# Output projection in two pairs of banks, with the samples' tile ahead of the prompt's last half and token halves of 256 and 320

## The chip, the cores and the metric

One core of a Trainium2 chip runs the whole program. The metric is device time in microseconds (us), the median of several runs. The engines named below are TensorE (PE; PEld is its weight load), VectorE (DVE), ScalarE (ACT), GpSimd (POOL) and SyncE (SP, which here issues nearly all transfers). Each engine works through its own instruction list in order; semaphores are the only order between engines.

## The reference, cut to what matters

The kernel computes one decoder layer for 512 prompt tokens and 64 sample tokens (8 samples of 8), 576 columns in all. The first half is attention and a convolution, whose results are concatenated. The change is in what follows:

```
mix = jnp.concatenate([attn, c], axis=-1) @ w_out     # 1024 -> 1024
x = x + _rmsnorm(mix, g_post_mix)
h = _rmsnorm(x, g_pre_ffn)
u = h @ w_up                                          # 1024 -> 2 * 2816
u_ext = jnp.concatenate([ffn_hist, u], axis=1)
u = _causal_dwconv(u_ext, w_ffn_dw, b_ffn_dw)         # width 3
gate, val = jnp.split(u, 2, axis=-1)
f = (jax.nn.silu(gate) * val) @ w_down
x = x + _rmsnorm(f, g_post_ffn)
```

Everything is float32. The products of `w_up` and `w_down` are computed from operands that are split into a high and a low part.

## The kernel before

The tokens are five tiles: tiles 0 to 3 are 128 prompt tokens each, tile 4 is the 64 sample tokens. PSUM has eight banks of 128x512: Z0, Z1, SC0, SC1 (scores), TB0, TB1 (transposes), OB (attention output) and SM.

**The end of the attention.** Sample b is handled in round b of eight; in each, TensorE multiplies probabilities with eight pages of values (`weigh(b, u)`), and other work is put between the pages (`fill(b, u)`). `sum_rows` gives the denominators, VectorE's `norm_out(b)` divides, TensorE's `turn_out(b)` transposes the result through a bank and ScalarE's `put_out(b)` copies it to `oT`. When all eight are there, VectorE makes four copies from `oT` into `mixT` (semaphore `mix_put`, line 1802), and only then can the samples' tile be mixed.

**The output projection.** `mix_half(t, nh, part)` multiplies tile t with half nh (512 columns) of `w_out`, in two parts; it is written to bank Z0 or Z1 by nh, for every tile. Tile 4 is written as two partial sums of 64 rows, which VectorE adds. For every tile ScalarE's `mix_squares` and VectorE's `mix_rows` compute the norm, scale by the gain g_post (line 1683), add to x and square again; ScalarE's `row_root` and VectorE's `scale_rows` give the second norm; TensorE's `h2_tile` transposes the scaled tile through TB0 and TB1; VectorE's `put_h2` multiplies by the gain on the way out; ScalarE's `h2_upper` and GpSimd's `rest_h2` split it into `h2hi` and `h2lo` (semaphore `h2_put`, two per tile). Because all tiles share Z0 and Z1, a tile waits until the one before has left its bank (`t1_put`).

**The up-projection.** It runs over 22 feature blocks f. For each, `up_group(f, n)` is 24 matmuls into one bank: n // 2 is the half of the tokens (288 columns each), n % 2 is gate or value. Weights are split by ScalarE (`split_up`: `wuhi`) and GpSimd (`rest_up`: `wulo`, semaphore `wu_lo`). ScalarE copies each group out (`put_up`), VectorE convolves and multiplies. The first two blocks are in a written-out order, since the late tiles are still on their way: halves with tiles 0 to 2 first.

The order around the change is written out by hand, one list for each engine. On TensorE, tile 0 is mixed in round 6, tiles 1 and 2 in round 7, with the transposes of the convolution's history (`turn_history`, which waits for `histF`) between them, then tile 3 with `turn_out(7)` in the middle, `h2_tile(2)`, `up_group(0, 0)` and `(0, 1)`, the wait for `mix_put`, tile 4, `h2_tile(3)`, `up_group(1, 0)` and `(1, 1)`, `h2_tile(4)`, and from there the second halves of blocks 0 and 1 and all other blocks. At the end the down-projection uses `y_banks`; its samples' partial sums lie in SC0.

Of the kernel before, what the change touches and what calls it, by code (L numbers as in the profile page):

```python
# [21 lines left out]
ALU = mybir.AluOpType  # L22
ACT = mybir.ActivationFunctionType
# [5 lines left out]
P = 128  # L29
# [47 lines left out]
def tok(t):  # L77
    return P if t < 4 else TS
# [14 lines left out]
def build_layer(nc, a):  # L93
    ctx = ExitStack()
    with ctx:
# [182 lines left out]
        XO = (4, 0, 1, 2, 3)  # L278
        TILES = [(what, i) for i in range(4) for what in "vk"] + [("q", i) for i in range(4)]
# [196 lines left out]
        bank8 = [OB, SM, TB0, TB1, SC0, SC1, Z0, Z1]  # L476
# [4 lines left out]
        def _(pe):  # L481
# [283 lines left out]
            def mix_half(t, nh, part):  # L765
                m = tok(t)
                if part == 0 and t:
                    pe.wait_ge(s["t1_put"], 2 * (t - 1) + nh + 1)
                if t == 4:
                    for e in range(2):  # L770
                        k = 2 * part + e
                        for x in range(2):
                            ins = pe.matmul(Z[nh][64 * x:64 * x + 64, :], mixT[:, 4 * x + k, TP_:TOK],
                                            wo[:, 4 * x + k, nh * TP_:(nh + 1) * TP_], start=(k == 0), stop=(k == 3))
                    if part:
                        ins.then_inc(s["mo_done"], 1)
                    return
                for k in range(4 * part, 4 * part + 4):
                    ins = pe.matmul(Z[nh][0:m, :], mixT[:, k, t * P:t * P + m],  # L779
                                    wo[:, k, nh * TP_:(nh + 1) * TP_], start=(k == 0), stop=(k == KC - 1))  # L780
                if part:
                    ins.then_inc(s["mo_done"], 1)
# [11 lines left out]
            def h2_tile(t):  # L794
                m = tok(t)
                pe.wait_ge(s["h2_ready"], t + 1)
                if t == 0:
                    pe.wait_ge(s["hf_put"], 2)
                for j in range(2):
                    if t:  # L800
                        pe.wait_ge(s["h2_raw"], 2 * t + j - 1)
# [108 lines left out]
            mix_half(3, 0, 0)  # L910
            mix_half(3, 0, 1)
            turn_out(NB - 1)
            mix_half(3, 1, 0)
            mix_half(3, 1, 1)
            pe.wait_ge(s["ot_put"], NB)
            h2_tile(2)

            def up_group(f, n):
                half, u = n // 2, n % 2
                if f >= 2:  # L920
                    pe.wait_ge(s["ux_put"], 4 * (f - 2) + n + 1)
                for k in range(KC):
                    for j, (w, x) in enumerate(((wuhi[f % 2], h2hi), (wuhi[f % 2], h2lo), (wulo[f % 2], h2hi))):
                        ins = pe.matmul(bank8[4 * (f % 2) + n][:, 0:HALF], w[:, k, u * P:(u + 1) * P],  # L924
                                        x[:, k, half * HALF:(half + 1) * HALF], start=(k == 0 and j == 0),
                                        stop=(k == KC - 1 and j == 2))
# [113 lines left out]
        def _(act):  # L1040
# [72 lines left out]
            def put_out(b):  # L1113
                act.wait_ge(s["ot_done"], b + 1)
                act.activation(oT[:, b, :], TB0[:, 0:P], ACT.Copy).then_inc(s["ot_put"], 1)
# [109 lines left out]
            def mix_squares(t):  # L1225
                m = tok(t)
                for nh in range(2):
                    if t < 4:
                        act.wait_ge(s["mo_done"], 2 * t + nh + 1)
# [4 lines left out]
                    src = Z[nh][:, :] if t < 4 else m4[0:m, nh * TP_:(nh + 1) * TP_]  # L1234
                    act.activation(t1[0:m, t % 3, nh * TP_:(nh + 1) * TP_], src, ACT.Square,
                                   accum_out=ss2[0:m, 2 * t + nh:2 * t + nh + 1]).then_inc(s["mo_sq"], 1)
                act.wait_ge(s["mo_sum"], t + 1)
                act.activation(r2[0:m, t:t + 1], r2[0:m, t:t + 1], ACT.Sqrt, bias=epsr[0:m], scale=1.0 / D).then_inc(s["mo_rt"], 1)

            def row_root(t):  # L1240
                m = tok(t)
                act.wait_ge(s["x1_sq"], t + 1)
                act.activation(r3[0:m, t:t + 1], ss3[0:m, t:t + 1], ACT.Sqrt, bias=epsr[0:m], scale=1.0 / D).then_inc(s["x1_rt"], 1)

            def h2_upper(t):
                for j in range(2):
                    n = 2 * t + j
# [150 lines left out]

            def put_up(f, half):
# [3 lines left out]
                for u in range(2):  # L1403
# [3 lines left out]
                    if half == 0:  # L1407
                        ins = act.activation(ux[:, f % 2, u, 2:2 + HALF], bk[:, 0:HALF], ACT.Copy)
                    else:
                        r = TP_ - HALF  # L1410
                        act.activation(ux[:, f % 2, u, 2 + HALF:2 + TP_], bk[:, 0:r], ACT.Copy)
                        ins = act.activation(ux[:, f % 2, u, 2 + TP_:UXW].rearrange("p (b x) -> p b x", b=NB)[:, :, 2:UXS],  # L1412
                                             bk[:, r:HALF].rearrange("p (b t) -> p b t", b=NB), ACT.Copy)
# [57 lines left out]
        def _(dve):  # L1471
# [193 lines left out]
            def mix_rows(t):  # L1665
                m = tok(t)
                if t == 4:
                    for nh in range(2):
                        cols = slice(nh * TP_, (nh + 1) * TP_)
                        dve.wait_ge(s["mo_done"], 2 * t + nh + 1)  # L1670
                        mo.then(dve.tensor_copy(upperM[0:m, :], Z[nh][64:64 + m, :]))
                        dve.tensor_tensor(m4[0:m, cols], Z[nh][0:m, :], upperM[0:m, :], ALU.add).then_inc(s["m4_put"], 1)
                        dve.wait_ge(s["m4_put"], nh + 1)
                dve.wait_ge(s["mo_sq"], 2 * t + 2)
                dve.tensor_tensor(r2[0:m, t:t + 1], ss2[0:m, 2 * t:2 * t + 1], ss2[0:m, 2 * t + 1:2 * t + 2], ALU.add).then_inc(s["mo_sum"], 1)
                dve.wait_ge(s["mo_rt"], t + 1)
# [3 lines left out]
                for nh in range(2):  # L1680
                    cols = slice(nh * TP_, (nh + 1) * TP_)
                    src = Z[nh][:, :] if t < 4 else m4[0:m, cols]
                    dve.scalar_tensor_tensor(t1[0:m, t % 3, cols], src, r2[0:m, t:t + 1],  # L1683
                                             gPost[0:m, cols], ALU.mult, ALU.mult).then_inc(s["t1_put"], 1)
                if t == 0:
# [3 lines left out]
                dve.wait_ge(s["t1_put"], 2 * t + 2)  # L1689
                dve.tensor_tensor(x1[t][0:m, :], x1[t][0:m, :], t1[0:m, t % 3, :], ALU.add).then_inc(s["x1_ready"], 1)  # L1690
                dve.wait_ge(s["x1_ready"], t + 1)
# [3 lines left out]
            def scale_rows(t):  # L1695
                m = tok(t)
                dve.wait_ge(s["x1_rt"], t + 1)
# [3 lines left out]
            def put_h2(t):  # L1701
                m = tok(t)
                for j in range(2):
                    n = 2 * t + j
# [86 lines left out]
            mix_rows(2)  # L1791
            scale_rows(2)
            norm_out(NB - 1)
            put_h2(1)
# [92 lines left out]
        def _(pool):  # L1887
# [59 lines left out]
            def rest_h2(t):  # L1947
                m = tok(t)
                for j in range(2):
                    n = 2 * t + j  # L1950
# [15 lines left out]
            rest_up(1)  # L1966
            rest_h2(3)
            rest_h2(4)
# [107 lines left out]
```

## Time and profile before

| what | value |
|---|---|
| median of 3 runs | 1016.22 us (1012.92 to 1019.4) |
| profiled execution | 1014.6 us, of which the span of instructions is 1012.8 us |
| mean granted clock of TensorE | 0.962 |
| busy share of the span: PE, PEld, DVE, ACT, POOL | 91%, 70%, 63%, 44%, 44% |

Times in the rows are us from the start of the span. Round 7 starts at about 481 us, the output projection of tile 1 at 490.91 us, the up-projection at 552.94 us, the down-projection at 856.86 us. A granted clock of 1.00 is 2.4 GHz, 0.50 is 1.2 GHz.

### The profile page before, as it was taken

What the parts mean: (1) busy time and instruction counts of PE and PEld (TensorE: products, weight loads), DVE (VectorE), ACT (ScalarE), POOL (GpSimd) and SP (SyncE); (2) the same over time, 40 slices, a digit from 0 to 9 for tenths busy, and PEclk for the clock granted to TensorE, in tenths of its full rate; (3) what the DMA queues carried; (4) which work ended last, traced back from release to release, by engine and by line L of the source; (5) the groups of instructions that cost most, each with busy time, mean ns of one, the idle gap of its engine ahead of it and who ended that gap; (6) DMA issues with size and microseconds to landing.
All of it is one profiled execution on the core that took longest, in us unless ns stands there. A gap on an engine that the chain in (4) does not pass through costs nothing.

```text
span 1012.8 us, 19639 instructions
## 1 busy us (share of the span) xinstructions
PE 926.6 (91%) x7520; PEld 706.0 (70%) x7520; DVE 638.3 (63%) x949; ACT 443.6 (44%) x893; POOL 446.8 (44%) x401
## 2 busy tenths in 40 slices
PE   5897999999988688889898789999999999999996
PEld 4554765555555455555455589999999999788884
DVE  4668785655558539662226468888888889424225
ACT  4464777777766336432312233333333332234333
POOL 1333768686845134300003345555555554333441
PEclk9998999999999799799899989999999999999998
DMA  9995999999998968995943112222222221222222
GB/s 344 346 402 187 377 362 380 379 387 355 363 334 314 331 209 265 356 339 189 271 125 98 42 43 84 83 84 84 84 84 84 84 84 42 83 83 84 83 79 93
DMA packets 134599, 205.06 MB, mean 202 GB/s; under 512 B 10097, under 2 KB 55154, under 8 KB 134080
## 3 DMA queue, kind: packets, MB, share of 16 engines
q1 hardware_dynamic: 134027, 202.69, 57.8%
q8 instruction: 59, 0.97, 0.4%
q10 hardware_dynamic: 479, 1.13, 0.3%
q14 instruction: 34, 0.28, 0.1%
HBM read 198.46 MB, written 5.68 MB: 202 GB/s over the span
## 4 chain that ended last, share of the span: by engine, by line
PE 68%; ACT 8%; POOL 6%; DVE 6%; issue 4%; DMA 4%; SPq 4%; POOLq 0%; ACTq 0%; DVEq 0%
PE tp L924 7%; PE z L924 6%; PE sc L924 6%; PE z L779 6%; POOL conv L1912 4%; PE z L649 4%; PE ob L924 4%; PE sc L551 4%; PE sm L924 3%; PE ob L613 3%; PE tp L955 3%; PE z L955 3%; PE ob L955 3%; PE z L636 2%; PE z L761 2%
## 5 line engine op out<-in xcount | busy, mean ns | idle before, releaser
L1912 POOL TENSOR_TENSOR conv<-conv,prod 128x576 f32<-128x576 f32 x120 | 170.5, 1421 | 101.4 <-ACT prod L1156 86.1
L1502 DVE STREAM_TRANSPOSE kT<-kN 128x2048 f32<-128x2048 f32 x64 | 146.0, 2298 | 53.6 <-DMA kN<-in_cache_k 39.9
L1155 ACT ACTIVATE prod<-glu,consts 128x512 f32<-128x512 f32 x124 | 89.2, 719 | 54.0 <-POOL conv L1912 43.7
L1958 POOL TENSOR_TENSOR wulo<-wu,wuhi 128x2048 fp32r<-128x2048 f32 x22 | 102.5, 4661 | 12.8 <-ACT wuhi L1223 12.8
L1976 POOL TENSOR_TENSOR wdlo<-wd,wdhi 128x1024 fp32r<-128x1024 f32 x22 | 58.7, 2670 | 83.4 <-ACT wdhi L1429 83.4
L649 PE MATMUL z<-hT,wz 128*128 128x512 f32 x192 | 85.4, 598 | 0.0
L1842 DVE TENSOR_TENSOR cvo<-cvo,sg 128x576 f32<-128x576 f32 x22 | 85.0, 3861 | 0.0
L551 PE MATMUL sc<-kT,qS 128*32 128x256 f32 x1024 | 65.3, 399 | 11.2 <-DVE kT L1502 7.1
L613 PE MATMUL ob<-vN,pT 128*32 128x128 f32 x2048 | 72.4, 289 | 2.1 <-DMA vN<-in_cache_v 1.8
L613 PEld LDWEIGHTS ob<-vN,pT 128*32 128x32 f32 x2048 | 58.8, 141 | 20.9 <-issue 15.8
L1954 POOL TENSOR_TENSOR h2lo<-h2raw,h2hi 128x512 fp32r<-128x512 f32 (+1 forms) x10 | 11.4, 1164 | 135.2 <-ACT h2hi L1250 135.2
L1835 DVE SCALAR_TENSOR_TENSOR cvo<-ux,small,cvo 128x512 f32<-128x512 f32 x88 | 66.2, 752 | 3.1
L636 PE MATMUL z<-hT,wz 128*128 128x288 f32 x256 | 64.6, 411 | 1.4 <-DVE hT L1493 1.4
L649 PEld LDWEIGHTS z<-hT,wz 128*128 128x128 f32 x192 | 35.5, 190 | 43.2 <-issue 43.2
L1428 ACT ACTIVATE fThi<-fT 128x1152 fp32r<-128x1152 f32 x22 | 25.7, 1167 | 85.3 <-issue 81.2
L1994 POOL COPY last<-ux 128x2 f32<-128x2 f32 x44 | 10.2, 232 | 118.8 <-ACT ux L1412 118.8
L779 PE MATMUL z<-wo,hT 128*128 128x512 f32 x128 | 59.6, 622 | 2.2 <-DVE t L1683 2.2
L1816 DVE TENSOR_TENSOR fThi<-fT,fThi 128x128 fp32r<-128x128 f32 x22 | 6.4, 290 | 85.1 <-ACT fThi L1428 85.1
L636 PEld LDWEIGHTS z<-hT,wz 128*128 128x128 f32 x256 | 48.5, 192 | 16.2 <-issue 3.4
L551 PEld LDWEIGHTS sc<-kT,qS 128*32 128x32 f32 x1024 | 33.7, 115 | 32.1 <-issue 8.6
L924 PE MATMUL tp<-h2hi,wuhi 128*128 128x288 f32 x176 | 53.1, 302 | 2.2 <-POOL h2lo L1954 2.2
L1090 ACT ACTIVATE S<-sc 128x512 f32<-128x512 f32 x32 | 35.2, 1119 | 42.1 <-PE sc L551 41.9
(325 smaller groups left out, 2467.9 us busy)
## 6 DMA issues: line engine op xcount, KB each, us to landing
kN<-in_cache_k SPq DMA_DIRECT2D x256, 256.0 KB, 4.9
vN<-in_cache_v SPq DMA_DIRECT2D x256, 256.0 KB, 4.3
wu<-in_w_up SPq DMA_DIRECT2D x44, 512.0 KB, 4.7
wd<-in_w_down SPq DMA_DIRECT2D x22, 512.0 KB, 3.8
wz<-in_w_z SPq DMA_DIRECT2D x20, 512.0 KB, 6.9
wo<-in_w_out SPq DMA_DIRECT2D x1, 4096.0 KB, 15.3
xA<-in_x_prompt SPq DMA_DIRECT2D x4, 512.0 KB, 6.6
wq<-in_w_qkv SPq DMA_DIRECT2D x1, 2048.0 KB, 14.6
```

What stands on the lines that cost most here:

```text
L551: ins = pe.matmul(SC[x][32 * h4:32 * h4 + 32, :].rearrange("p (a g k) -> p a g k", a=2, g=2)[:, :, g, :], qS[:, hc, :], kT[:, 2 * (j % 2): ...
L613: ins = pe.matmul(OB[32 * hp:32 * hp + 32, 0:P], w, vN[:, c % 4, i, hp * P:(hp + 1) * P], start=False, stop=(u == SUPER - 1 and i == 3))
L636: ins = pe.matmul(Z[half][:, 0:HALF], wz[:, i % 2, k, u, :], hT[:, k, half * HALF:(half + 1) * HALF], start=(k == 0), stop=(k == KC - 1))
L649: ins = pe.matmul(Z[x % 2][:, 0:TP_], wz[:, x // 2 % 2, k, x % 2, :], hT[:, k, 0:TP_], start=(k == 0), stop=(k == KC - 1))
L779: ins = pe.matmul(Z[nh][0:m, :], mixT[:, k, t * P:t * P + m], wo[:, k, nh * TP_:(nh + 1) * TP_], start=(k == 0), stop=(k == KC - 1))
L924: ins = pe.matmul(bank8[4 * (f % 2) + n][:, 0:HALF], w[:, k, u * P:(u + 1) * P], x[:, k, half * HALF:(half + 1) * HALF], start=(k == 0 and ...
L955: ins = pe.matmul(y_banks[nh][t][:, :], x[slot][:, k2, t * P:t * P + P], w[slot][:, k2, :], start=(kk == 0 and k2 == 0 and j == 0), stop=( ...
L1155: act.activation(dst[:, 0:TP_], glu[:, i, j:j + TP_], ACT.Copy, scale=w_cv[:, i, j:j + 1])
L1502: dve.transpose(kT[:, u % 4, :, :].rearrange("p c (i k) -> p i c k", i=4), kN[:, c % 3, :, :].rearrange("p i (c k) -> p i c k", k=32)).the ...
L1842: me3.then(dve.tensor_tensor(cvo[:, f % 2, 0, :], cvo[:, f % 2, 0, :], sg2[:, f % 2, :], ALU.mult))
L1912: pool.tensor_tensor(conv[:, i, :], conv[:, i, :], prod[:, n % 2, :], ALU.add).then_inc(s["prod_used"], 1)
L1958: pool.tensor_tensor(wulo[f % 2][:, :, :], wu[f % 2][:, :, :, :].rearrange("p k u n -> p k (u n)"), wuhi[f % 2][:, :, :].bitcast(F32), ALU ...
```

## The change

- Even tiles are mixed into Z0 and Z1, odd tiles into SC0 and SC1. A tile waits for the tile two before it; tile 1 waits for the last users of the scores' banks.
- On TensorE the samples' tile (4) is mixed ahead of the second half of tile 3, and before any group of the up-projection. The order of the tiles behind the mixing is 0, 1, 2, 4, 3 (`PLACE`), on all engines.
- `turn_out(7)` uses SM, not TB0, and stands after the first quarter of tile 3. VectorE's `norm_out(7)` is put into the middle of `mix_rows(2)`, which is split in two for it, and `put_h2(1)` goes ahead of `scale_rows(2)`. On ScalarE `put_out(7)` goes ahead of `split_up(0)`.
- The token halves are 256 columns (tiles 0 and 1) and 320 (tiles 2, 3 and 4). The first groups wait for tiles 0 and 1 alone.
- Odd blocks of the up-projection use Z0 and Z1 for the first half, SC0 and SC1 for the second; so the first down products of the samples wait for another copy.

```diff
+        MIXED = [(0, 0), (0, 1), (1, 0), (1, 1), (2, 0), (2, 1), (3, 0), (4, 0), (4, 1), (3, 1)]
+        PLACE = (0, 1, 2, 4, 3)
+        FH = 256
...
-        bank8 = [OB, SM, TB0, TB1, SC0, SC1, Z0, Z1]
+        bank8 = [OB, SM, TB0, TB1, Z0, Z1, SC0, SC1]
+        mix_banks = [(Z0, Z1), (SC0, SC1)]
...
                 pe.wait_ge(s["o_norm"], b + 1)
-                if b == NB - 1:
-                    pe.wait_ge(s["h2_raw"], 3)
-                pe.transpose(TB0[:, 0:P], oN[:, :], ident).then_inc(s["ot_done"], 1)
+                pe.transpose((SM if b == NB - 1 else TB0)[:, 0:P], oN[:, :], ident).then_inc(s["ot_done"], 1)
...
                 m = tok(t)
-                if part == 0 and t:
-                    pe.wait_ge(s["t1_put"], 2 * (t - 1) + nh + 1)
+                bank = mix_banks[t % 2][nh]
+                if part == 0:
+                    if t == 1:
+                        pe.wait_ge(s["nb_ready"], 3 * NB)
+                        pe.wait_ge(s["s_put"], 4 * NB)
+                    elif t:
+                        pe.wait_ge(s["t1_put"], 2 * (t - 2) + nh + 1)
...
             mix_half(3, 0, 0)
+            turn_out(NB - 1)
             mix_half(3, 0, 1)
-            turn_out(NB - 1)
+            h2_tile(2)
+            pe.wait_ge(s["mix_put"], 1)
+            for n in range(4):
+                mix_half(4, n // 2, n % 2)
             mix_half(3, 1, 0)
             mix_half(3, 1, 1)
-            pe.wait_ge(s["ot_put"], NB)
-            h2_tile(2)
 
             def up_group(f, n):
                 half, u = n // 2, n % 2
+                cols = (slice(0, FH), slice(FH, TOK))[half]
                 if f >= 2:
                     pe.wait_ge(s["ux_put"], 4 * (f - 2) + n + 1)
+                elif f == 1 and half == 0:
+                    pe.wait_ge(s["m4_put"], u + 1)
+                elif f == 1:
+                    pe.wait_ge(s["t1_put"], 8 + u + 1)
...
-            pe.wait_ge(s["h2_put"], 6)
-            pe.wait_ge(s["den_inv"], NB)
+            pe.wait_ge(s["h2_put"], 4)
+            pe.wait_ge(s["ot_put"], NB)
             pe.wait_ge(s["wu_lo"], 1)
             up_group(0, 0)
             up_group(0, 1)
-            pe.wait_ge(s["mix_put"], 1)
-            for n in range(4):
-                mix_half(4, n // 2, n % 2)
-            h2_tile(3)
+            h2_tile(4)
             pe.wait_ge(s["wu_lo"], 2)
             up_group(1, 0)
+            h2_tile(3)
             up_group(1, 1)
-            h2_tile(4)
             pe.wait_ge(s["h2_put"], 2 * TT)
...
                 if nh == 0 and kk == 0:
-                    pe.wait_ge(s["ux_put"], 4 * FT_N - 3)
+                    pe.wait_ge(s["ux_put"], 4 * FT_N - 1)
...
             mix_squares(2)
             row_root(2)
-            split_up(0)
             h2_upper(1)
             put_out(NB - 1)
+            split_up(0)
             h2_upper(2)
-
+            split_up(1)
+
+            mix_squares(4)
+            row_root(4)
             mix_squares(3)
             row_root(3)
-            split_up(1)
+            h2_upper(4)
             h2_upper(3)
-            mix_squares(4)
-            row_root(4)
-            h2_upper(4)
...
             scale_rows(1)
             put_h2(0)
-            mix_rows(2)
+            mix_norm(2)
+            norm_out(NB - 1)
+            mix_add(2)
+            put_h2(1)
             scale_rows(2)
-            norm_out(NB - 1)
-            put_h2(1)
...
             put_h2(2)
+            mix_rows(4)
+            scale_rows(4)
             mix_rows(3)
             scale_rows(3)
+            put_h2(4)
             put_h2(3)
-            mix_rows(4)
-            scale_rows(4)
-            put_h2(4)
...
             rest_up(1)
+            rest_h2(4)
             rest_h2(3)
-            rest_h2(4)
```

`mix_norm(t)` and `mix_add(t)` are the two halves of the old `mix_rows(t)`: up to the scaling by g_post, and from the sum with x on.

## Rows read from the trace of the kernel before

**Rows 1.** Windows, a feature block: from:to, length, busy us (instructions) by engine, clock, DMA

```profile
613.29:625.93 12.64, 12.64 (x98) 12.64 (x97) 11.05 (x15) 4.15 (x8) 6.52 (x9) 1.00 0.34 100
```

**Rows 2.** Chain of what ended last, 480 to 640 us: start, us, what

```profile
508.88 2.83 PE tp L791 x44
...
523.52 6.87 PE z L779 x16
530.39 2.79 PE ob L613 x96
...
533.72 0.93 PE tp L803 x8
...
557.91 3.16 PE sm L924 x24
561.07 7.02 PE z L773 x32
...
582.61 8.85 PE tp L924 x48
...
595.84 4.77 POOL wulo L1958
...
600.65 4.97 PE ob L924 x24
...
608.78 6.39 PE tp L924 x48
```

**Rows 3.** Timeline of TensorE: start, us, what, in brackets idle before and its releaser

```profile
490.91 8.83 PE L779 MATMUL z<-wo,hT 128*128 128x512 f32 x16 [2.25 <-DVE t L1683]
...
552.94 0.40 PE L924 MATMUL ob<-h2hi,wuhi 128*128 128x288 f32 x1 [3.57 <-POOL h2lo L1954]
...
579.71 0.70 PE L803 MATMUL tp<-consts,t 64*128 64x64 f32 x8 [4.28 <-DVE t L1699]
582.61 0.61 PE L924 MATMUL tp<-h2hi,wuhi 128*128 128x288 f32 x1 [2.20 <-POOL h2lo L1954]
```

**Rows 4.** Windows of half a us; the last three columns: granted clock, DMA share, GB/s

```profile
488.50:489.00 0.50, 0.16 (x4) 0.00 (x0) 0.00 (x0) 0.50 (x1) 0.00 (x0) 0.98 0.76 291
...
492.00:492.50 0.50, 0.50 (x2) 0.14 (x1) 0.50 (x1) 0.00 (x0) 0.00 (x0) 0.50 0.70 262
```

**Rows 5.** SP's timeline, and the DMA issues (KB each, us to landing): the history's load

```profile
494.40 0.58 SPq L378 DMA_DIRECT2D histF<-in_state_ffn  x1
...
histF<-in_state_ffn SPq DMA_DIRECT2D x1, 352.0 KB, 10.3
```

**Rows 6.** Timeline of VectorE

```profile
531.88 1.41 DVE L1683 SCALAR_TENSOR_TENSOR t<-z,small,gPost 128x512 f32<-128x512 f32 x2
...
536.44 0.76 DVE L1699 TENSOR_SCALAR t<-x,small 128x1024 f32<-128x1024 f32 x1
...
537.58 1.28 DVE L1708 TENSOR_TENSOR h2raw<-tp,consts 128x512 f32<-128x512 f32 x2
541.97 4.58 DVE L1802 COPY hT<-oT 64x128 f32<-64x128 f32 x4 [3.12 <-ACT oT L1115]
...
552.11 0.79 DVE L1675 TENSOR_TENSOR small<-small 128x1 f32<-128x1 f32 x1 [1.85 <-ACT t L1235]
...
618.19 4.64 DVE L1836 SCALAR_TENSOR_TENSOR cvo<-ux,small,cvo 128x64 f32<-128x64 f32 x1
```

**Rows 7.** Timeline of GpSimd

```profile
539.00 2.50 POOL L1954 TENSOR_TENSOR h2lo<-h2raw,h2hi 128x512 fp32r<-128x512 f32 x2 [11.94 <-ACT h2hi L1250]
541.44 4.51 POOL L1958 TENSOR_TENSOR wulo<-wu,wuhi 128x2048 fp32r<-128x2048 f32 x1
```

**Rows 8.** Timeline of ScalarE

```profile
536.12 1.89 ACT L1223 ACTIVATE wuhi<-wu 128x2048 fp32r<-128x2048 f32 x1
538.29 1.23 ACT L1250 ACTIVATE h2hi<-h2raw 128x512 fp32r<-128x512 f32 x2 [0.28 <-DVE h2raw L1708]
```

**Rows 9.** Chain of what ended last, down-projection

```profile
858.24 1.36 PE sm L955 x6
```

More of the change, by code:

```diff
@@ L772, in mix_half @@
                         for x in range(2):
-                            ins = pe.matmul(Z[nh][64 * x:64 * x + 64, :], mixT[:, 4 * x + k, TP_:TOK],
+                            ins = pe.matmul(bank[64 * x:64 * x + 64, :], mixT[:, 4 * x + k, TP_:TOK],
                                             wo[:, 4 * x + k, nh * TP_:(nh + 1) * TP_], start=(k == 0), stop=(k == 3))
@@ L778, in mix_half @@
                 for k in range(4 * part, 4 * part + 4):
-                    ins = pe.matmul(Z[nh][0:m, :], mixT[:, k, t * P:t * P + m],
+                    ins = pe.matmul(bank[0:m, :], mixT[:, k, t * P:t * P + m],
                                     wo[:, k, nh * TP_:(nh + 1) * TP_], start=(k == 0), stop=(k == KC - 1))
@@ L795, in h2_tile @@
                 m = tok(t)
-                pe.wait_ge(s["h2_ready"], t + 1)
+                pe.wait_ge(s["h2_ready"], PLACE[t] + 1)
                 if t == 0:
@@ L800, in h2_tile @@
                     if t:
-                        pe.wait_ge(s["h2_raw"], 2 * t + j - 1)
+                        pe.wait_ge(s["h2_raw"], 2 * PLACE[t] + j - 1)
                     for k in range(4):
@@ L910, in _ @@
             mix_half(3, 0, 0)
+            turn_out(NB - 1)
             mix_half(3, 0, 1)
-            turn_out(NB - 1)
+            h2_tile(2)
+            pe.wait_ge(s["mix_put"], 1)
+            for n in range(4):
+                mix_half(4, n // 2, n % 2)
             mix_half(3, 1, 0)
             mix_half(3, 1, 1)
-            pe.wait_ge(s["ot_put"], NB)
-            h2_tile(2)
             def up_group(f, n):
                 half, u = n // 2, n % 2
+                cols = (slice(0, FH), slice(FH, TOK))[half]
                 if f >= 2:
                     pe.wait_ge(s["ux_put"], 4 * (f - 2) + n + 1)
+                elif f == 1 and half == 0:
+                    pe.wait_ge(s["m4_put"], u + 1)
+                elif f == 1:
+                    pe.wait_ge(s["t1_put"], 8 + u + 1)
                 for k in range(KC):
                     for j, (w, x) in enumerate(((wuhi[f % 2], h2hi), (wuhi[f % 2], h2lo), (wulo[f % 2], h2hi))):
-                        ins = pe.matmul(bank8[4 * (f % 2) + n][:, 0:HALF], w[:, k, u * P:(u + 1) * P],
-                                        x[:, k, half * HALF:(half + 1) * HALF], start=(k == 0 and j == 0),
+                        ins = pe.matmul(bank8[4 * (f % 2) + n][:, 0:cols.stop - cols.start], w[:, k, u * P:(u + 1) * P],
+                                        x[:, k, cols], start=(k == 0 and j == 0),
                                         stop=(k == KC - 1 and j == 2))
                 ins.then_inc(s["up_done"], 1)
-            pe.wait_ge(s["h2_put"], 6)
-            pe.wait_ge(s["den_inv"], NB)
+            pe.wait_ge(s["h2_put"], 4)
+            pe.wait_ge(s["ot_put"], NB)
             pe.wait_ge(s["wu_lo"], 1)
@@ L1228, in mix_squares @@
                     if t < 4:
-                        act.wait_ge(s["mo_done"], 2 * t + nh + 1)
+                        act.wait_ge(s["mo_done"], MIXED.index((t, nh)) + 1)
                     else:
@@ L1246, in h2_upper @@
                 for j in range(2):
-                    n = 2 * t + j
+                    n = 2 * PLACE[t] + j
                     act.wait_ge(s["h2_raw"], n + 1)
@@ L1665, in mix_rows, with mix_norm @@
             def mix_rows(t):
+                mix_norm(t)
+                mix_add(t)
+            def mix_norm(t):
                 m = tok(t)
@@ L1669, in mix_rows @@
                         cols = slice(nh * TP_, (nh + 1) * TP_)
-                        dve.wait_ge(s["mo_done"], 2 * t + nh + 1)
-                        mo.then(dve.tensor_copy(upperM[0:m, :], Z[nh][64:64 + m, :]))
-                        dve.tensor_tensor(m4[0:m, cols], Z[nh][0:m, :], upperM[0:m, :], ALU.add).then_inc(s["m4_put"], 1)
+                        dve.wait_ge(s["mo_done"], MIXED.index((4, nh)) + 1)
+                        mo.then(dve.tensor_copy(upperM[0:m, :], mix_banks[0][nh][64:64 + m, :]))
+                        dve.tensor_tensor(m4[0:m, cols], mix_banks[0][nh][0:m, :], upperM[0:m, :], ALU.add).then_inc(s["m4_put"], 1)
                         dve.wait_ge(s["m4_put"], nh + 1)
-                dve.wait_ge(s["mo_sq"], 2 * t + 2)
+                dve.wait_ge(s["mo_sq"], 2 * PLACE[t] + 2)
                 dve.tensor_tensor(r2[0:m, t:t + 1], ss2[0:m, 2 * t:2 * t + 1], ss2[0:m, 2 * t + 1:2 * t + 2], ALU.add).then_inc(s["mo_sum"], 1)
-                dve.wait_ge(s["mo_rt"], t + 1)
+                dve.wait_ge(s["mo_rt"], PLACE[t] + 1)
                 mo.then(dve.reciprocal(r2[0:m, t:t + 1], r2[0:m, t:t + 1]))
@@ L1681, in mix_rows, with mix_add @@
                     cols = slice(nh * TP_, (nh + 1) * TP_)
-                    src = Z[nh][:, :] if t < 4 else m4[0:m, cols]
+                    src = mix_banks[t % 2][nh][:, :] if t < 4 else m4[0:m, cols]
                     dve.scalar_tensor_tensor(t1[0:m, t % 3, cols], src, r2[0:m, t:t + 1],
                                              gPost[0:m, cols], ALU.mult, ALU.mult).then_inc(s["t1_put"], 1)
+            def mix_add(t):
+                m = tok(t)
                 if t == 0:
@@ L1696, in scale_rows @@
                 m = tok(t)
[L1697 removed]
+                dve.wait_ge(s["x1_rt"], PLACE[t] + 1)
                 mo.then(dve.reciprocal(r3[0:m, t:t + 1], r3[0:m, t:t + 1]))
@@ L1703, in put_h2 @@
                 for j in range(2):
-                    n = 2 * t + j
+                    n = 2 * PLACE[t] + j
                     dve.wait_ge(s["h2_done"], n + 1)
@@ L1949, in rest_h2 @@
                 for j in range(2):
-                    n = 2 * t + j
+                    n = 2 * PLACE[t] + j
                     raw = h2raw[:, n % 2, :].rearrange("p (k t) -> p k t", k=4)[:, :, 0:m]
```

20 lines of the change are left out of this document (10 added, 10 removed).

## The prediction

> **What bounds the kernel now.** I read the windows over the whole span first, then the chain of what ended last, then each engine's timeline in the stretch that the diff touches. From 600.65 us on TensorE runs the up-projection with no gap: a window of one feature block of 12.64 us is TensorE-busy from end to end at granted clock 1.00, while VectorE, ScalarE and GpSimd have time left [rows 1]. Before 486 us the diff changes nothing. So what the change can win lies between 486 and 600.65 us, where the chain is TensorE's own work with other engines' steps in between [rows 2], and the later stage moves as a block.
>
> In that stretch TensorE's timeline shows its stops [rows 3]. A: 2.25 us before tile 1 of the output projection, waiting for VectorE to empty Z0 and Z1. C: 3.57 us before the first up group, waiting for the low part of h2 (h2lo). D: 4.28 us, then 2.20 us, around the transposes of the samples' tile. E is read from the chain: the two groups behind the 8.85 us row would end at 591.46 + 6.39 = 597.85, but block 2 starts at 600.65, when GpSimd's low weights (wulo) are there: 2.80 us. Each stop has a second price. After A, the granted clock is 0.98 when the engine goes idle and 0.50 a little later [rows 4], and the sixteen records take 8.83 instead of 6.87 us. After E, 24 matmuls take 4.97 instead of 3.16 us: 1.8 us more. After D the excess is 8.85 - 6.39 = 2.46 us.
>
> **Up to the end of tile 2 (call it T0; 523.52 + 6.87 = 530.39 before).** Tile 1 now writes SC0 and SC1. Its wait is for the last scores' users, which are done long before, as the last probabilities are computed from them. So A goes: 2.25 us idle and 8.83 - 6.87 = 1.96 us of low clock, since without a gap the engine is at full clock from 488.5 us [rows 4]. T0 becomes 530.39 - 4.2 = 526.2. What is late next is the history (histF): its transposes move from 508.88 to 504.7, and its load, issued at 494.40 and landing 10.3 us later, arrives at 504.7 [rows 2, 5]. Its issue doesn't move, since SP is held by V loads and a wait on page 56's product, which is earlier than the change. I book 0; the bound above is in the rivals.
>
> **From T0 to the mixing of the samples.** TensorE's order is: three products and the row sums, up to 3.33; h2 transposes of tile 1, 0.93; a quarter of tile 3 (eight records, half of 6.87), 3.44; one transpose of the attention output, about an eighth of 0.93; another quarter, 3.44; h2 transposes of tile 2, 0.93 [rows 2]. That is T0 + 12.2, and none of it waits (tile 2 is scaled by T0 + 11 at the latest, below). Then it waits for mix_put, four small VectorE copies of attention output. Before, the copies were covered by half of tile 3, 6.87 us, and by two up groups; now everything on TensorE's queue stands behind them, so their time has to be found on four engines.
>
> VectorE: in the old order it reached put_h2(1) at 537.58, T0 + 7.2. The new order leaves out the scaling (0.76, with its reciprocal and the wait for ScalarE's root 1.3), and loses 0.4 because norm_out now waits for the row sums at 3.33 while the scaling by g_post ends at 2.9 [rows 2, 6]. So put_h2(1) starts at T0 + 6.3 and ends at 7.6. GpSimd's h2lo pair follows 1.42 us behind its start (539.00 - 537.58), at 7.7, for 2.50 us [rows 6, 7]. ScalarE ends its part 1.95 us behind it (538.29 + 1.23), at 8.25, copies oT out by 8.5, and now splits the weights: wuhi ready at 8.5 + 1.89 = 10.4 [rows 8]. From then GpSimd wants to run wulo(0), 4.51 us.
>
> From 7.7 on, VectorE has the scaling (1.0 with its reciprocal) and four copies of 0.2; GpSimd has the h2lo pair and wulo. Can they run side by side? [rows 6, 7] say no. The four copies took 4.58 us, from 541.97 to 546.55, and wulo ran from 541.44 to 545.95, so the last 0.6 us hold nearly all of them, 0.2 each; a sum of one column took 0.79 us and ended at 552.90, when an h2lo pair ended; and at 618.19 an instruction over 64 columns took 4.64 us, having lost to a wulo that came between two VectorE instructions. So they take turns. 2.50 + 1.0 + 0.8 us in turns would last from 7.7 to 12.0, but wulo asks at 10.4 and gets its turn between two VectorE instructions, at about 11.2. Some of the copies are then behind it. I followed both orders (h2lo first, or the scaling first by some hundredths): in both wulo runs from 11.0 to 11.4 and on for 4.5 us, and mix_put comes at T0 + 16.3. TensorE idles 16.3 - 12.2 = 4.1 us, and pays 1.8 us of clock behind it. So stop C is not removed but moved: 5.9 us against 5.4.
>
> The Trainium skill has a rule for this turn-taking, "SBUF — State Buffer", section "Who interferes with whom": VectorE copies and tensor_scalars in a two-port mode, and operations with two SBUF inputs, share a locked port pair with GpSimd, and the loser blocks for the whole instruction. By it the scaling and the copies would be held by h2lo as well as by wulo, which speaks against this change; the rows show a copy held by wulo and a two-input sum held by h2lo, but no copy held by h2lo. By the rule the sum is the one here; if h2lo held no copy, the copies would end near T0 + 9.5 and the gain would be 5.9 us larger (the first rival).
>
> **From the mixing of the samples to block 2** (all in us after T0). Mixing, 7.02 + 1.8: 25.1. Rest of tile 3, 6.87: 32.0. Then up(0,0) and up(0,1). A group of 288 columns is 6.39 / 2 = 3.2 us, 133 ns a matmul; one of 512 columns is 1.36 / 6 = 227 ns [rows 2, 9]. The line through both gives 120 ns at 256 and 146 ns at 320 columns, that is 2.9 and 3.5 us a group: four groups of a block take what they took. So 37.8. Samples' transposes: before, the tile took 579.71 - (561.07 + 7.02) = 11.6 us from mixing to transposes [rows 2, 3], so it is ready at 36.7 at the latest: no stop, and D is covered, by the rest of tile 3 and two up groups. Transposes, 0.5: 38.3. up(1,0): 41.2. Tile 3 is scaled some 7.2 + 0.4 us behind its mixing (T0 to 537.58 before, plus ScalarE's turn behind the samples' root), at 39.6: no stop. Transposes 0.93, up(1,1) 2.9: 45.0. Now all of h2 is needed: VectorE can start on tile 3 when half of its transposes are done, 41.7, and h2lo ends 3.92 us behind (539.00 + 2.50 - 537.58) [rows 6, 7]: 45.6, so a stop of 0.6 us, short enough that I book no low clock. Four groups of 3.5 us: the first two end at 52.6, all at 59.6. wulo(2) follows the second by 600.65 - 591.46 = 9.2 us as before (a table load, the gate's sigmoid, wuhi, wulo): 61.8, so stop E is 2.2 us and its clock price stays.
>
> Block 2 thus starts at 526.2 + 61.8 = 588.0, against 600.65: **12.7 us earlier**. By stops: A gives 4.2, C costs 0.5, D (8.9 with its clock) gives 8.3, E 0.6.
>
> **Edits with one answer.** The new bank order of odd blocks and the samples' down bank (SC0, now emptied by the third group of the last block, not the first) cost nothing: that group ends 3.5 us before TensorE starts down, and SC0 is wanted 24 matmuls of 227 ns later. SP's waits all come earlier or equal. ScalarE's copies of 256 and 320 columns hold what those of 288 held.
>
> **Rivals.** (1) The copies pass. VectorE keeps winning, or h2lo doesn't hold it: mix_put comes before T0 + 12.2, stop C vanishes with its clock, and the later covers still hold: 12.7 + 5.9 = 18.6 us, 997.6. For it: only one copy is shown held. Against: wulo got between two VectorE instructions in the last row of [rows 6]. (2) histF is late: the V load ahead of its landing is now issued 4.2 us earlier and shares the DMA engines. Its 1 MB at the 262 to 291 GB/s of this stretch [rows 4] is some 3.8 us; a stop of that size at 504.7 leaves 8.9 us, 1007.3. For it: no slack at all. Against: one queue, and histF is ahead in it. (3) Slower: 256 columns don't go below 133 ns because loading 128 columns of weights sets the pace. Then each block loses 48 x 13 ns = 0.62 us, 22 blocks 13.7 us: 1.0 us slower than before, 1017.2. It decides from a floor of 132 ns, where the loss equals the gain. Against: the transposes, whose weights are 128 columns of float32 too, go at 0.93 / 8 = 116 ns [rows 2]. The Trainium skill, "TensorE: Matmul & The Clock Gate", section "LDWEIGHTS (loading the stationary operand)", would put such a load at an estimated 107 ns, which makes this rival unlikely too.
>
> **How the numbers follow.** The sum is against the profiled execution, 1014.6 us, which lies 1.6 us under the median of 1016.22: 1016.2 - 12.7 = 1003.5. Chances: forecast 0.70, (1) 0.12, (2) 0.12, (3) 0.06. About 10 us, 1%, is what a measurement here can tell from no change. The forecast's own spread is some 2.5 us (low clock for the 0.6 us stop 1.8 more, the clock's price of 1.6 to 2.5 a stop), so 0.14 of its 0.70 falls within 1%; with (2) and most of (3) that is 0.30; slower by over 1% 0.03; faster by over 1% 0.67. The range reaches half into (1) and covers (2), and the runs shown lie 3 us to either side of their median: 997 to 1010.
>
> **What would show it.** A: no idle at 488.7 and sixteen records in 6.9 us. C: TensorE idle some 4 us before the samples' mixing, released by VectorE's copies, which in turn end with a wulo; if wulo starts only after them, (1) is right. D: under 1 us. E: about 2.2 us before block 2, at 588 us. Rates: 120 and 146 ns a matmul; over 128 at 256 columns is (3). An idle before the history's transposes is (2). I would be wrong if one of the covered chains, the samples' tile above all, were longer than its old row.

## The result, and the profile after

| | median us | ratio to the kernel before (95% interval) |
|---|---|---|
| kernel before, 20 runs | 1019.15 (1011.69 to 1022.36) | |
| changed kernel, 20 runs | 1011.06 (1004.75 to 1015.14) | 0.9932 (0.9911 to 0.9952) |
| changed kernel again, 12 runs beside 24 of before | 1010.73 | 0.9924 (0.9898 to 0.9950) |

The change makes the kernel faster by 0.7%, about 7 us by the ratio and 8.1 by the medians. I had forecast 12.7 us and 1003.5 us, with a range up to 1010: the sign was right, the gain was too large, and the time lies outside. Part of the distance is the base: over 20 runs the kernel before has a median 2.9 us above the one of the three runs that I started from.

The two profiled executions can't be compared by their ends: both spans are 1012.8 us. Round 7's turn of the attention output starts at 486.32 us before and at 495.41 in the changed kernel, that is 9.1 us later, in a part that the diff doesn't touch; in the eleven further profiles of the runs below it lies between 486.98 and 496.33. So I measure from that turn, by three marks: the end of tile 2 (T0), the start of block 2, the start of the down-projection. Behind the last mark 155.8 to 155.9 us are left in both kernels.

| us between marks | turn to T0 | T0 to block 2 | block 2 to down | turn to end |
|---|---|---|---|---|
| before | 44.1 | 70.3 | 256.2 | 526.5 |
| before, second profile | 44.9 | 70.2 | 256.2 | 527.2 |
| forecast | 39.9 | 61.8 | 256.2 | 513.8 |
| changed | 41.9 | 61.9 | 257.7 | 517.4 |
| changed, second profile | 44.1 | 62.0 | 256.3 | 518.2 |

T0 to block 2 is as forecast; the columns on either side of it are where the forecast failed. The chain of the changed kernel (start, us, what) answers to [rows 2]; in the middle is the stretch of [rows 1]:

```profile
515.89 2.83 PE tp L798 x44
...
530.47 6.87 PE z L786 x16
537.34 2.79 PE ob L617 x96
...
552.99 8.66 PE z L780 x32
561.65 7.06 PE sc L786 x16
...
582.65 7.32 PE tp L938 x48
...
594.37 4.79 POOL wulo L1977
...
599.20 4.39 PE ob L938 x24
603.60 3.10 PE sm L938 x24
606.70 7.04 PE tp L938 x48
```

T0 is 537.34. The mixing of the samples starts 15.65 us behind it (16.3 forecast), the rest of tile 3 at 24.3 (25.1), block 2 at 61.86 (61.8). Where the 48 matmuls of 288 columns took 6.39 us, 48 of 320 take 7.04.

TensorE's timeline, against [rows 3]: the idle time of stop A is gone, stop C is there, and the two stops around the samples' transposes are gone but for 0.75 us before 582.65, where 0.6 was forecast.

```profile
495.41 0.48 PE L625 MATMUL tp<-consts,oN 128*128 128x128 f32 x1 [0.20 <-ACT pT L1121]
...
497.69 9.06 PE L786 MATMUL sc<-wo,hT 128*128 128x512 f32 x16
...
552.99 7.38 PE L780 MATMUL z<-wo,hT 128*64 128x512 f32 x26 [3.54 <-DVE hT L1821]
```

But the sixteen records of tile 1 take 9.06 us as if stop A were still there. The windows of half a us, against [rows 4], show the granted clock (third from the end) low, 1.2 GHz, from 495 to 501.5 us in one piece, with TensorE busy:

```profile
495.00:495.50 0.50, 0.30 (x5) 0.10 (x1) 0.00 (x0) 0.35 (x1) 0.00 (x0) 0.50 0.85 266
498.00:498.50 0.50, 0.50 (x1) 0.18 (x1) 0.00 (x0) 0.50 (x1) 0.00 (x0) 0.50 1.02 332
501.00:501.50 0.50, 0.50 (x2) 0.24 (x1) 0.50 (x1) 0.00 (x0) 0.00 (x0) 0.50 0.86 315
502.00:502.50 0.50, 0.50 (x3) 0.24 (x2) 0.50 (x1) 0.00 (x0) 0.00 (x0) 1.00 0.77 295
```

VectorE's and GpSimd's timelines, against [rows 6, 7], show the taking of turns behind stop C:

```profile
545.02 1.86 DVE L1717 TENSOR_SCALAR t<-x,small 128x1024 f32<-128x1024 f32 x1
546.81 6.12 DVE L1821 COPY hT<-oT 64x128 f32<-64x128 f32 x4
```

```profile
545.06 2.96 POOL L1973 TENSOR_TENSOR h2lo<-h2raw,h2hi 128x512 fp32r<-128x512 f32 x2 [11.07 <-ACT h2hi L1261]
547.97 4.50 POOL L1977 TENSOR_TENSOR wulo<-wu,wuhi 128x2048 fp32r<-128x2048 f32 x1
```

The scaling takes 1.86 us where it took 0.76, the h2lo pair 2.96 where it took 2.50, and the four copies 6.12 us, until wulo is through at 552.47.

The second profile of the changed kernel shows another first column. Tile 1 runs at full clock, and TensorE then waits for the history:

```profile
490.21 0.48 PE L625 MATMUL tp<-consts,oN 128*128 128x128 f32 x1
...
492.48 7.13 PE L786 MATMUL sc<-wo,hT 128*128 128x512 f32 x16
...
511.24 3.67 PE L798 MATMUL tp<-consts,histF 16*128 16x16 f32 x44 [2.48 <-DMA histF<-in_state_ffn]
```

The history's load lands 11.8 and 11.9 us behind its issue in these two profiles, 10.3 in [rows 5]. In the first of them:

```profile
503.79 0.58 SPq L381 DMA_DIRECT2D histF<-in_state_ffn  x1
...
histF<-in_state_ffn SPq DMA_DIRECT2D x1, 352.0 KB, 11.8
```

It landed at 515.6; TensorE came at 515.8, just behind it, thanks to the low clock.

### The profile page after: what moved, and what is told of

Read it like the earlier page. It is cut to its first block, busy times and chain, and to the rows that moved or that the text cites. A ratio compares the mean times of both kernels' runs of the same rounds, so it can differ in the third digit from the quotient of the medians.

```text
span 1012.8 us, 19641 instructions
## 1 busy us (share of the span) xinstructions
PE 928.8 (92%) x7520; PEld 706.0 (70%) x7520; DVE 641.2 (63%) x949; ACT 443.4 (44%) x893; POOL 443.9 (44%) x401
## 4 chain that ended last, share of the span: by engine, by line
PE 60%; SPq 17%; DVE 7%; issue 6%; DMA 5%; ACT 4%; POOL 2%; ACTq 0%; DVEq 0%; POOLq 0%
SPq L328 8%; PE tp L938 8%; PE sc L938 7%; SPq L315 6%; PE z L938 6%; PE ob L938 3%; PE sm L938 3%; PE tp L966 3%; PE z L786 3%; PE z L966 3%; PE ob L966 3%; PE ob L617 2%; PE sc L786 2%; DMA kN<-in_cache_k 2%; DVE kT L1513 2%
## 5 line engine op out<-in xcount | busy, mean ns | idle before, releaser
L651 PE MATMUL z<-hT,wz 128*128 128x512 f32 x192 | 89.1, 619 | 0.0
L1973 POOL TENSOR_TENSOR h2lo<-h2raw,h2hi 128x512 fp32r<-128x512 f32 (+1 forms) x10 | 11.9, 1215 | 133.0 <-ACT h2hi L1261 133.0
L1855 DVE SCALAR_TENSOR_TENSOR cvo<-ux,small,cvo 128x64 f32<-128x64 f32 x88 | 64.0, 727 | 0.0
L1861 DVE TENSOR_TENSOR cvo<-cvo,sg 128x576 f32<-128x576 f32 x22 | 58.6, 2662 | 0.0
L555 PEld LDWEIGHTS sc<-kT,qS 128*32 128x32 f32 x1024 | 33.1, 113 | 33.4 <-DVE kT L1513 10.3
L938 PE MATMUL tp<-h2hi,wuhi 128*128 128x320 f32 x176 | 54.5, 310 | 0.8 <-POOL h2lo L1973 0.8
L1101 ACT ACTIVATE S<-sc 128x512 f32<-128x512 f32 x32 | 35.3, 1122 | 44.1 <-PE sc L555 43.9
## 6 DMA issues: line engine op xcount, KB each, us to landing
kN<-in_cache_k SPq DMA_DIRECT2D x256, 256.0 KB, 4.7
vN<-in_cache_v SPq DMA_DIRECT2D x256, 256.0 KB, 4.3
wq<-in_w_qkv SPq DMA_DIRECT2D x1, 2048.0 KB, 15.6
```

The lines of the kernel that those rows point to most:

```text
L555: ins = pe.matmul(SC[x][32 * h4:32 * h4 + 32, :].rearrange("p (a g k) -> p a g k", a=2, g=2)[:, :, g, :], qS[:, hc, :], kT[:, 2 * (j % 2): ...
L651: ins = pe.matmul(Z[x % 2][:, 0:TP_], wz[:, x // 2 % 2, k, x % 2, :], hT[:, k, 0:TP_], start=(k == 0), stop=(k == KC - 1))
L938: ins = pe.matmul(bank8[4 * (f % 2) + n][:, 0:cols.stop - cols.start], w[:, k, u * P:(u + 1) * P], x[:, k, cols], start=(k == 0 and j == 0 ...
```

## The experiments

The theory after this result (S, H and R in the expectations): the sum from T0 on holds; ahead of it the history's landing takes back most of what the freed banks give; and 256 with 320 columns costs more than 288 twice. Rivals: the first column is chance of the clock; the rates are equal and the 1.5 us came from elsewhere; stop C doesn't come from the taking of turns between VectorE and GpSimd. The line numbers move by one or two from kernel to kernel. "Stretch" is turn to end.

**The changed kernel again.** 

> The changed kernel once more, for a second profile. Theory S (the stops decide, and the clock behind stop A is lost whether or not TensorE stops there): from the transpose of the attention output in round 7 to the end again 517.4 us, within 1 us; tile 1's sixteen records again some 9.0 us, the later ones 6.9 to 7.1. Rival V (the low clock there was chance, and is gone in most executions): tile 1 in 6.9 us and the stretch 515.3 us. Against the kernel before: 7 to 9 us faster by both.

Ratio 0.9924, stretch 518.2. Neither theory had it: tile 1 took 7.1 us as rival V said, and yet turn to T0 is 44.1, 2.1 more than in the first profile: tile 1 gave 1.9 us, but the wait for the history took 2.48, and behind it TensorE lost 1.5 us more to the low clock than in the first profile. This made the history the main suspect.

**Copies first.**

```diff
             rest_h2(0)
             rest_h2(1)
             pool.wait_ge(s["pv_done"], NB * SUPER - 2)
+            pool.wait_ge(s["mix_put"], 1)
             rest_up(0)
```

> GpSimd's first wulo waits until VectorE's four copies are through. Theory S with turn-taking between VectorE and GpSimd: the copies are held by the h2lo pair alone and end some 11.5 us after tile 2 is mixed, not 15.6; TensorE's 3.5 us stop before the samples' mixing goes to under 0.5, and its 1.6 us of low clock with it; stop D stays under 1 us, stop E 2 us: 4.5 to 5.2 us faster than the changed kernel. Rival L (the copies are long by themselves, or held by h2lo for most of the time): the stop stays above 2 us and the gain is under 2 us.

T0 to block 2: 57.1 us, 4.8 less than the changed kernel; stop C is gone and the mixing has its 7.0 us back. The mixing in the chain, then the four copies, with wulo behind them:

```profile
550.14 7.02 PE z L780 x32
```

```profile
545.72 1.86 DVE L1717 TENSOR_SCALAR t<-x,small 128x1024 f32<-128x1024 f32 x1
547.50 1.80 DVE L1821 COPY hT<-oT 64x128 f32<-64x128 f32 x4
```

```profile
545.76 2.95 POOL L1973 TENSOR_TENSOR h2lo<-h2raw,h2hi 128x512 fp32r<-128x512 f32 x2 [11.06 <-ACT h2hi L1261]
549.44 4.56 POOL L1977 TENSOR_TENSOR wulo<-wu,wuhi 128x2048 fp32r<-128x2048 f32 x1 [0.73 <-DVE hT L1821]
```

Their longest took 1.29 us, held by the second h2lo; the others 0.2. So a copy is held by h2lo as well, and rival L falls. Stretch 515.6 (the history was waited for here too, 1.14 us); ratio 0.9876 (0.9823 to 0.9930). That interval holds the changed kernel's 0.9924, so the time alone doesn't show the gain; the profiles do. The idle time at D is 1.2 us here, a little over the 1 us expected.

**Halves of 288.**

```diff
-        FH = 256
+        FH = HALF
...
-            pe.wait_ge(s["h2_put"], 4)
+            pe.wait_ge(s["h2_put"], 6)
```

> The changed kernel with token halves of 288 again; the first groups wait for tile 2 too. Theory R (256 and 320 columns cost more than twice 288): from block 2 to the down-projection 256.2 us instead of 257.7, and no new stop before the first groups, since h2lo of tile 2 is ready 10 us earlier: 1.5 us faster than the changed kernel. Rival (the rate is the same, the 1.5 us came from elsewhere): the stretch stays at 257.7. Rival W (256 columns are needed to start in time): a stop of over 1 us before the first up group.

Block 2 to down is 256.23 us, and the second profile of the changed kernel has 256.25. That looks like the rival, until the first group is looked at, which is at low clock here and wasn't there (first the chain with 288, then the changed kernel's second profile):

```profile
594.10 4.98 PE ob L938 x24
599.09 3.16 PE sm L938 x24
602.24 6.40 PE tp L938 x48
```

```profile
596.27 3.13 PE ob L938 x24
599.40 2.88 PE sm L938 x24
602.28 7.04 PE tp L938 x48
609.32 5.76 PE z L938 x48
```

Without the excess over 3.16 and 2.88 us a group, the stretch is 254.4 us with 288, as in the kernel before (256.2 - 1.8), and 256.0 in both profiles of the changed kernel: 1.6 us for 20 blocks. Theory R holds, by the profiles; the ratio's interval overlaps that of the changed kernel. The two chains also show where the 1.6 us lies. A matmul takes 5.76 / 48 = 120.0 ns with 256 columns, 7.04 / 48 = 146.7 with 320, 6.40 / 48 = 133.3 with the 288 of the second half, and 1.36 / 6 = 226.7 with 512 [rows 9]: one straight line of (146.7 - 120.0) / 64 = 0.417 ns a column. Of these only the first half's 288 columns lie off it, at 3.16 / 24 = 131.7 ns, 1.6 ns below. Over the 48 such matmuls of a block and 20 blocks that makes 1.5 us. Why the first half is faster isn't shown. T0 to block 2 is 62.0, so 256 columns aren't needed for the start: rival W falls. Ratio 0.9870 (0.9833 to 0.9906).

**Halves of 128.** The same line, `FH = 128`. 

> The changed kernel with token halves of 128 and 448. Theory F (loading 128 columns of weights sets a floor near 117 to 120 ns, which 256 columns just touch): 128 columns take 117 to 120 ns a matmul and 448 about 200, 53 ns more a pair than 288 twice, so 2.5 us a block and some 55 us in all: about 1065 us. Rival (the line of 227 ns at 512 and 132 at 288 goes on below): 66 ns at 128 columns, and the time of the changed kernel.

Median of two runs 1064.1 us, ratio 1.0427 (1.0387 to 1.0467), with this chain in blocks 2 and 4:

```profile
601.76 2.68 PE sm L938 x24
604.44 9.78 PE tp L938 x48
...
632.12 2.68 PE sm L938 x24
634.79 9.97 PE tp L938 x48
```

A matmul of 128 columns takes 2.68 / 24 = 112 ns, one of 448 takes 204 and later 208, where the line above would give 200; that difference stays open. So there is a floor, a little lower than I wrote, and the rival with its 66 ns falls. That it comes from the loading of 128 columns of weights is argued, not shown.

**Stop A back.**

```diff
                     if t == 1:
+                        pe.wait_ge(s["t1_put"], nh + 1)
                         pe.wait_ge(s["nb_ready"], 3 * NB)
```

> The changed kernel with tile 1 of the output projection waiting for tile 0's scaling again, as with one pair of banks. Theory S: the idle of 2.2 us comes back, and the sixteen records take 8.8 to 9 us either way, so tile 2 is mixed 2.2 us later than in the changed kernel: 2 us slower. Forecast before the result: 4.2 us slower, idle and clock. Rival: under 1 us, since the history's load or something else sets the time.

Turn to T0 is 44.9, against 41.9 and 44.1; the ratio is 0.9921 (0.9888 to 0.9953), against 0.9924 of the changed kernel in the same session. The idle 2.24 us is back, and no loss can be measured: the 2 us of theory S would lie inside these intervals. The profiles say 0.9 to 3 us; they don't decide, as both clocks and the history differ.

**Early history.** The load is issued in round 6, behind those of x.

```diff
-                if b == NB - 1:
-                    sp.wait_ge(s["kt_ready"], NB * SUPER)
-                    sp.dma_start(histF[0:16, :], a["state_ffn"][0].rearrange("b w n -> (b w) n")).then_inc(s["histf_loaded"], 16)
...
                     for t in range(2):
                         sp.dma_start(x1[t][:, :], a["x_prompt"][0, t * P:(t + 1) * P, :]).then_inc(s["xa_loaded"], 16)
+                    sp.wait_ge(s["kt_ready"], NB * SUPER)
+                    sp.dma_start(histF[0:16, :], a["state_ffn"][0].rearrange("b w n -> (b w) n")).then_inc(s["histf_loaded"], 16)
```

> The changed kernel with the history's load issued in round 6, behind the loads of x, instead of in round 7. Theory H (the history's landing, not the stop or the clock, sets when TensorE gets past its transposes in round 7): the transposes start 18.5 to 19 us behind the round's turn of the attention output when the clock is full and 20.5 when it is low for tile 1, against 20.4 to 21.8 in the four profiles so far, with no idle before them: 0.5 to 2.5 us faster than the changed kernel. Rival (the load only happens to land then): still 20.4 to 21 us, no gain. The stops C, D and E stay as they are.

Ratio 0.9874 (0.9846 to 0.9902). In this profile tile 1 had the low clock (9.15 us) and the transposes came 20.5 us behind the turn, without idle: turn to T0 42.1, no better than the changed kernel's first profile. The better half of the theory had to be seen at full clock, so I ran it again beside a partner with stop A.

**Early history, second run.** 

> The early history alone once more, on the same chip as the run above: 40 to 42 us from the turn of the attention output to the end of tile 2, depending on tile 1's clock; 2 to 4 us faster than the run above.

**Early history with stop A back.** Both edits. 

> The changed kernel with the early history and with tile 1 waiting for tile 0's scaling again, to be held against the early history alone. Theory H (the history's landing took what the freed banks gave): from the turn of the attention output to the end of tile 2 44.5 to 45 us, 2.5 to 4.5 us more than with the early history alone (42.0, and 40.1 with all four edits), where the same wait cost 0.9 us against the second profile of the changed kernel. Rival (stop A is worth nothing, as the clock takes what the idle time gives): within 1 us of the early history alone.

```profile
492.35 8.83 PE L786 MATMUL sc<-wo,hT 128*128 128x512 f32 x16 [2.25 <-DVE t L1698]
...
510.26 2.90 PE L798 MATMUL tp<-consts,histF 16*128 16x16 f32 x44
```

```profile
490.37 0.47 PE L624 MATMUL tp<-consts,oN 128*128 128x128 f32 x1
...
492.63 7.13 PE L785 MATMUL sc<-wo,hT 128*128 128x512 f32 x16
...
508.84 2.90 PE L797 MATMUL tp<-consts,histF 16*128 16x16 f32 x44
```

The first fence is the partner, the second the early history alone: its tile 1 at full clock, and transposes 18.5 us behind the turn. Turn to T0 is 40.1, against 44.1 with stop A: the 4.0 us of the forecast (39.9 and 44.1), once the history isn't in the way. By time the early history alone is at 0.9902 (0.9871 to 0.9933) and the partner at 0.9921 (0.9892 to 0.9949), which can't be told apart; the verdict rests on the profiles.

**Old order of the tiles.** Banks and halves as in the changed kernel, the samples' tile behind tile 3 on every engine.

```diff
             mix_half(3, 0, 1)
-            h2_tile(2)
-            pe.wait_ge(s["mix_put"], 1)
-            for n in range(4):
-                mix_half(4, n // 2, n % 2)
             mix_half(3, 1, 0)
             mix_half(3, 1, 1)
+            h2_tile(2)
...
             up_group(0, 1)
-            h2_tile(4)
+            pe.wait_ge(s["mix_put"], 1)
+            for n in range(4):
+                mix_half(4, n // 2, n % 2)
+            h2_tile(3)
             pe.wait_ge(s["wu_lo"], 2)
             up_group(1, 0)
-            h2_tile(3)
             up_group(1, 1)
+            h2_tile(4)
```

> The changed kernel (two pairs of banks, halves of 256 and 320, the attention output turned early) with the samples' tile behind the whole of tile 3 again, on every engine. Theory S: the copies are hidden again (stop C gone, 5 us), and the samples' tile stops TensorE again, 3 us before its transposes and 2 us behind them, with 2.5 us of clock, since its chain from mixing to transposes is 11.6 us and two groups cover 5.7: 1 to 3 us slower than the changed kernel. Forecast before the result: 8.3 us of stop D come back and 5.9 us of stop C go, 2.4 us slower. Rival (the order is what the change lives by): over 6 us slower.

T0 to block 2 is 66.2 us, 4.3 more than in the changed kernel; the ratio 0.9947 (0.9925 to 0.9968). Stop C is gone. In its place:

```profile
564.87 1.09 PE L810 MATMUL tp<-consts,t 128*128 128x128 f32 x8 [1.24 <-DVE t L1717]
568.44 0.55 PE L935 MATMUL z<-h2hi,wuhi 128*128 128x256 f32 x1 [2.48 <-DVE m L1687]
...
579.94 0.42 PE L935 MATMUL tp<-h2hi,wuhi 128*128 128x320 f32 x1 [2.20 <-POOL h2lo L1973]
```

The first and last are late tiles, as expected. The middle one is not: block 1's groups want Z0, where the samples' sums still lie. The order is worth 4.3 us with these banks, of which 2.48 is that middle wait; it is more than I had (2.4) and less than the rival's 6. The time alone can't tell it from the changed kernel, as the ratios' intervals overlap.

**All four.** Copies first, 288, early history, and ScalarE splits block 2's weights ahead of block 0's sigmoid:

```diff
-                if 2 <= f + 1 < FT_N:
+                if 3 <= f + 1 < FT_N:
                     split_up(f + 1)
...
                 put_up(f, 1)
+                if f == 0:
+                    split_up(2)
```

> Copies first, halves of 288 and the early history together, and ScalarE splits the weights of block 2 ahead of block 0's sigmoid. If the shares add: 1.6 us of rate, 5.1 us of stop C, 0.5 to 2.5 us of the history, 1 to 3 us of stop E and its clock: from the turn of the attention output in round 7 to the end 517 to 518 us becomes 506 to 509, 8 to 12 us faster than the changed kernel and 16 to 19 us faster than the kernel before. Rival (what is gained is given back at the next stop): under 6 us against the changed kernel.

Median 997.34 us, ratio 0.9790 (0.9753 to 0.9828): it beats both kernels. Turn to T0 40.2, T0 to block 2 55.5, block 2 to down 254.7, stretch 506.2: 11.2 to 12.0 us less than the changed kernel, and 20.3 to 21.0 less than the kernel before, above the 16 to 19 expected. What the fourth edit gives by itself was not run. Stop E is now 1.4 us, and only wulo and GpSimd's small copies stand in it:

```profile
577.86 0.66 POOL small L2004
...
579.51 4.59 POOL wulo L1978
...
584.14 3.43 PE ob L937 x24
587.57 3.16 PE sm L937 x24
```

**The kernel before again.** 

> The kernel before once more, for a second profile: from the turn of the attention output in round 7 to the end of tile 2 44 to 45 us, from there to block 2 70.3 us, from there to the down-projection 256.2 us or, without low clock, 254.5. No idle before the history's transposes, which come 22.5 us behind the turn.

The marks are 44.9, 70.2 and 256.2 us, against 44.1, 70.3 and 256.2 in the first profile; ratio to itself 0.9986 (0.9950 to 1.0023). The history's load is issued 8.6 us behind the turn, at 491.72, and lands 12.0 us after that, and its transposes come 23.4 us behind the turn, without idle: in the kernel before the load is as late as in the changed one, and nobody waits for it.

```profile
500.32 0.58 SPq L378 DMA_DIRECT2D histF<-in_state_ffn  x1
...
histF<-in_state_ffn SPq DMA_DIRECT2D x1, 352.0 KB, 12.0
```

## Why the prediction was wrong, step by step

- **Base.** 1016.22 was a low draw: over 20 runs 1019.15. This alone moves the forecast to 1006.4.
- **Turn to T0, the step that failed.** I let T0 move by 4.2 us and booked 0 for the history, although my own numbers had its landing and TensorE at the same 504.7 us. The load landed 11.8 and 11.9 us behind its issue instead of 10.3, and was issued 8.4 and 9.1 us behind the turn instead of 8.1. The wait is that of rival (2), smaller than the 3.8 us I had priced, but its reason, a V load issued earlier, isn't shown: the second profile of the kernel before has 8.6 and 12.0 us too, hidden there because TensorE comes 23.4 us behind the turn. The V load behind the history was indeed issued earlier without stop A, 10.7 to 12.7 us behind the turn against 14.7 to 15.5 with it, but the times from issue to landing overlap: 11.0 to 13.2 us against 10.3 to 12.0. What failed is that I took the landing from one profile, for a step without slack: in the nine profiles with the late load it lands 18.4 to 22.0 us behind the turn, and the 18.4 is the one I read. In six profiles with the late load and without stop A, the history's transposes start 20.4 to 22.0 us behind the turn, not 18.5 as in the early history's second profile, four of them with a wait for the load (2.48, 1.14, 1.86 and 3.45 us), two late by a low clock on tile 1. The gain was 0 to 3 us. With the load out of the way it is 4.0 us where tile 1 runs at full clock (40.1 and 40.2 against 44.1 with stop A), and 2.9 where it doesn't (42.1 in the early history's first profile, against 44.9 in the two profiles with stop A that have the longer low clock).
- **The low clock behind A.** That it would stay away without the stop was half wrong: tile 1 took 9.06 to 9.19 us in four profiles in which TensorE hadn't stopped, and 7.13 to 7.36 in five. The clock had already fallen in the short waits of the round's start, in all of them; what differs is when it came back, 6.2 to 6.4 us behind the turn in the four and 2.2 to 2.8 in the five. In the four TensorE also waits 0.20 to 0.35 us for ScalarE right at the turn, as in the first profile's row above; among the five only one does, for 0.20. The two go together, but that this wait is the cause isn't shown. So the first profile's 2.0 us over the forecast are tile 1's clock, and the second's 4.2 are nearly all the history and the clock behind it.
- **C moved, not removed.** Right, with its cause: mix_put at T0 + 15.6 (16.3), idle 3.5 us (4.1), 1.6 us of clock (1.8). The rule of the Trainium skill, "SBUF — State Buffer", section "Who interferes with whom", is borne out where the rows of before were silent: with wulo out of the way one copy was held 1.29 us by h2lo.
- **D and E.** Right: 0.75 us left of D (0.6), 2.2 us at E, block 2 at 61.9. That this is so near 61.8 is partly luck: the samples' mixing ended 0.8 us early (24.3, not 25.1), and the way from there to the end of the first two groups of 320 columns took 0.8 us longer. E's low clock, which I let stay, was paid in the first profile (4.39 us for a group of 2.88) and hardly in the second (3.13).
- **The rates, the other term that was mis-sized.** The line through 288 and 512 columns was right: 120 and 146 ns forecast, 120.0 and 146.7 measured. Booked at nothing was the difference to the old block, because I took 133 ns for all four of its groups. That is the second half's row; the first half's stood beside it in [rows 2], 3.16 us for 24 matmuls, 132 ns. The old block takes 12.72 us, the new one 12.80: 1.6 us over 20 blocks. Rival (3) falls: the floor is at 110 to 112 ns, and at 256 columns nothing of it is seen.

From the profiles the gain is 8.3 us between T0 and block 2, 0 to 3 ahead of it, minus 1.6 behind it (with E's clock taken out on both sides), so 7 to 10; the timed 6.9 (4.9 to 9.1) agrees with its lower part. Against the forecast of 12.7, the turn to T0 lacks 1.2 to 4.2 us and the rates 1.6.

## What to carry to other kernels

When a stop is taken out, ask of the next thing with an outside clock, a transfer above all, when it lands; if the answer is the same microsecond, the gain isn't there, and moving its issue costs nothing. A copy that was long covered must be followed, once it stands on the path, through every engine that takes turns with its own, as VectorE's copies did here with GpSimd: a stop of 3.5 us and its clock went with one line. And before a new split is booked at nothing, add up the old groups one by one: two of the four were 1.6 ns a matmul faster than the row that the sum used.

## What the hardware showed beyond expectation

With 128 columns of weights loaded before each, float32r matmuls at full clock follow each other every 110 to 112 ns at 128 columns, 120 at 256, 147 at 320, 204 to 208 at 448 and 227 at 512; at 288 it is 132 in the first half of the tokens and 133 in the second. An idle time of about 2 us lowers the clock in some executions and not in others: behind a stop E of 2.21 us, the first group of 256 columns took 3.13 to 3.15 us in four profiles and 4.39 to 4.64 in four.
